# First gate item in plain form, sums of x moved behind it; bias of B1 asked for earlier; cache copies of group A later and denser

## The chip, the cores and the metric

One Trainium2 chip, all 8 of its NeuronCores, one program launched on all of them with different data. The metric is device time in microseconds of the slowest core, taken as the median over runs. In a profile, PE is TensorE, DVE is VectorE, ACT is ScalarE, POOL is GpSimd and SP is SyncE; L793 is line 793 of the kernel.

## What is computed

One inference step of a hybrid decoder layer, for a prompt (2 sequences of 8192 rows, model width 2048) and a sample group (128 sequences of 8 rows, with window caches). Cut to what matters here:

```
h   = x @ w_in + b_in            -> q, k, v, z_a of mixer A; q, k, v of B0, B1, B2; z_b; gates g_a, g_b
A   : causal window 128, 16 query heads, sink logits
B_g : windows (128, 512, 2048) with dilation (1, 4, 16), combined over g
y_a = o_a * silu(z_a);  y_b = o_b * silu(z_b)
m   = sigmoid(g_a) * (y_a @ w_br_a) + sigmoid(g_b) * (y_b @ w_br_b)
x   = LayerNorm(alpha * x + m @ w_out)
```

The outputs are also the last rows of rotated k and v of the prompt, and the sample caches moved on by 8 rows: nearly all of each cache (1 MB pieces of B2 and B1, 240 KB and 120 KB pieces of B0 and A) is only copied from one place in memory to another.

## The kernel before

Each core has 2048 prompt rows and 16 sample sequences. The program has three stages. The **attention stage** runs group after group: B2, B1, B0, A. `make_plan` cuts the projections into numbered pieces of 8 to 32 matmuls (B2 is pieces 0 to 99, B1 100 to 175, B0 176 to 279, A 280 to 433) and hangs every other step on a piece number with a priority: transposes, QK, exp, PV, loads, copies. Each engine walks the same list of steps and does its share, so the order on every engine is fixed by the plan. Step names: P and Z are projection pieces, W loads a quarter of a weight slot (L1376, queue of POOL), CL loads a piece of a sample cache (L1405, `cbk`, queue of POOL), CQ and CP use it (L752, L765), BIAS loads bias vectors (L1601, queue of SP; B1's at piece 96), FIN, FINL and FINY finish an attention unit (`nsum`, `dsum`, then `ytile` or `ya`; L1191 to L1222).

**Cache copies.** `act_attention` issues the memory-to-memory copies (L560) from ScalarE's queue, in group A only: from piece 290 up to 409, a big one at every piece divisible by 4 and a small one at every piece with remainder 2. What is left (50 big, 2 small) goes out in the gate stage, two or so per item.

**Gate stage.** The gates are 17 chunks of 128 columns over two halves of the rows, 32 items. An item is a 2 x 2 block product over two halves of the contraction and two blocks of 512 rows, done with 7 products instead of 8 (names M1 to M7, 8 matmuls of 128x512 each). This needs sums of x on VectorE (`dve_x`: X5, X2, X1, X7, X6, each 128x4096) and, per chunk, sums of weights (`dve_weights`: T1, D3, D4, T7, T6, each 128x1024, semaphore `cmb_rdy`), copies by ScalarE (L1000) and sums of the products by VectorE (L1263 to L1286), then the sigmoid in SBUF (L1003), the branch products MA1, MB1, MA2, MB2 (L816; 8 or 4 matmuls) and their multiplication with the gate (`dve_product`, L1308). GpSimd adds the two halves to `mo` (L1487). Later items also have a sample product S (L831 to L836).

The first item, q = 0, has an order of its own, HEAD. Its M3, M4, M5 and M2 are cut into halves of 4 matmuls (step G0, at pieces 434 to 441) and laid between the last QK and PV of attention, as filler; the sums they need are steps GW, GX and GW2 at pieces 430 to 438 in VectorE's list, between its own attention steps. M1, MB1, MB2, MA1, MA2, M7 and M6 follow once attention is over. MA1 waits for the last `ytile` (`y_done`). Items 1 and 2 (both halves of the rows, chunk 1) come next in the standard order M5, M2, M1, M3, M4, M7, M6, S, MA1, MB1, MA2, MB2. VectorE writes the weight sums of chunk 1 within item 0 and behind it.

**Output stage.** 68 blocks of 16 matmuls (L868) and the LayerNorm.

Of the kernel before, what the change touches and what calls it, by code (L numbers as in the profile page):

```python
# [73 lines left out]
def make_plan():  # L74
# [214 lines left out]
    for gi in (1, 2, 3):  # L289
        put(GROUPS[gi]["first_piece"] - 4, 9, op="BIAS", g=GROUPS[gi], t=GROUPS[gi]["tiles"][0])  # L290
# [27 lines left out]
def build_program():  # L318
# [49 lines left out]
    with top:  # L368
# [222 lines left out]
        HEAD = ["M3", "M4", "M5", "M2", "M1", "MB1", "MB2", "MA1", "MA2", "M7", "M6"]  # L591
        HEAD_BANK = dict(M3=0, M4=1, M5=2, M2=3, M1=4, MB1=6, MB2=7, MA1=5, MA2=4)
        n_full = n_copied = n_sum = n_sig = n_gated = n_m = n_mo = 0
        freed = {}
        for it in items:
            order, bank = (HEAD, HEAD_BANK) if it["q"] == 0 else (STD, STD_BANK)
            order = [x for x in order if x != "S" or it["samp"]]
            bank = dict(bank, M7=bank["M5"], M6=bank["M2"])
            it["order"], it["bank"] = order, {x: pg[bank[x]] for x in order}
            it["copied"] = {x: n_copied + i for i, x in enumerate(("M5", "M2", "M1"), 1)}  # L600
            n_copied += 3
            it["sum"] = {x: n_sum + i for i, x in enumerate(("C12", "F", "C21", "E", "C11", "C22"), 1)}
            n_sum += 6
            it["sig"] = {x: n_sig + i for i, x in enumerate(("C12", "C21", "C11", "C22", "SA", "SB"), 1)}
# [11 lines left out]
            done = dict(M5=(g_sum, it["sum"]["C11"]), M2=(g_sum, it["sum"]["C22"]), M1=(copied, it["copied"]["M1"]),  # L616
# [19 lines left out]
        def pe_attention(e):  # L636
            for st in steps:
# [41 lines left out]
                elif op == "G0":  # L679
                    it, nm = items[0], st["name"]  # L680
                    if st["half"] == 0:
                        if nm in ("M3", "M4"):
                            b = 0 if nm == "M3" else 1
                            e.wait_ge(acc_free[b], plan["use"][b])
                        elif nm == "M5":
                            e.wait_ge(tr_free, plan["count"]["tr"])
                        else:
                            e.wait_ge(c_fin, C_A)
                    pe_product(e, it, nm, 4 * st["half"], 4 * st["half"] + 4)
# [79 lines left out]
        def pe_product(e, it, nm, k0, k1):  # L769
# [3 lines left out]
            if k0 == 0:  # L773
                if it["free"].get(nm):
                    e.wait_ge(*it["free"][nm])
                if it["fresh"]:
                    if nm in ("M5", "M2"):
                        e.wait_ge(rawA_in[l % 2], 16 * (l // 2 + 1))
                    else:
                        e.wait_ge(cmb_rdy, 5 * l + ["M1", "M3", "M4", "M7", "M6"].index(nm) + 1)  # L780
                if it["q"] in (0, 2):
# [16 lines left out]
        def pe_branch(e, it, nm):  # L798
# [7 lines left out]
            if it["fresh"]:  # L806
                e.wait_ge(yw_in, 16 * (it["l"] + 1))
            if q == 0 and nm == "MA1":
# [30 lines left out]
        def pe_output(e):  # L839
            for it in items:  # L840
                for nm in it["order"]:
                    if it["q"] == 0 and nm in ("M3", "M4", "M5", "M2"):
                        continue
                    if it["q"] == 0 and nm == "M1":
                        e.wait_ge(exped, plan["count"]["u"])
# [62 lines left out]
        def act_attention(e):  # L908
# [79 lines left out]
        def act_output(e, big):  # L988
            for it in items:
                q, c, b = it["q"], it["c"], it["bank"]  # L990
                for _ in range(0 if not 2 <= it["l"] < 16 else 2 if it["p"] == 0 else 1 + (it["l"] % 3 > 0)):
                    if big:
                        bg_copy(e, big.pop(0))
                for nm, dst, old in (("M5", gB[0], "T1"), ("M2", gA[1], "T2"), ("M1", gA[0], "T1")):
                    e.wait_ge(g_full, it["full"][nm])
                    if q:
                        e.wait_ge(m_rdy, it["m_before"][old])
                    else:
# [868 lines left out]
```

## Time and profile before

| | |
|---|---|
| median of 3 runs | 1928.66 us (1919.76, 1928.66, 1943.69) |
| the profiled execution, its own time | 1918.98 us |
| its span, slowest core (core 1) | 1917.1 us |
| spans of cores 0 to 7 | 1885.1, 1917.1, 1915.4, 1885.7, 1885.1, 1915.5, 1911.2, 1882.0 us |
| PE busy on core 1 | 1815.9 us (95%) |
| DVE, ACT, POOL busy | 1035.2, 610.0, 568.9 us |

The span runs from the first to the last instruction of a core, and the time is 1.9 us above the slowest core's span. All rows are from this one execution. PE's busy time is modelled at its ends, so a share of 95% doesn't mean 95% of peak; idle time in front of an instruction stands in square brackets with what ended it.

### The profile page before, as it was taken

To read this page: it belongs to the slowest core of one execution; us is meant where nothing else is said; L and a number is where in the kernel's file an instruction comes from. 1 tells how busy PE (TensorE), PEld (TensorE's weight loads), DVE (VectorE), ACT (ScalarE), POOL (GpSimd) and SP (SyncE) were. 2 spreads that over 40 slices of the span, in tenths; PEclk is the share of its full clock that TensorE was granted. 3 is DMA by queue.
4 is the path that set the end of the run, shared out by engine and by line. 5 is a ranking of instruction groups with operands and counts; after the bars stand their busy time and mean duration, and the time that the engine had idled before them with its cause. 6 is when DMAs were issued, how large, how long until landed. Compare 5 with 4: busy or idle time off the path is not lost.

```text
span 1917.1 us, 34412 instructions; the slowest of 8 cores (1882.0 to 1917.1 us)
## 1 busy us (share of the span) xinstructions
PE 1815.9 (95%) x11498; PEld 943.5 (49%) x11498; DVE 1035.2 (54%) x1683; ACT 610.0 (32%) x928; POOL 568.9 (30%) x1206
## 2 busy tenths in 40 slices
PE   4899989999999988999998899999999999999997
PEld 1444444456665654656554444544454454434443
DVE  1445445554666535556667754444443444349877
ACT  0333332223544434555555322222222222100000
POOL 3565546654444432232232122121221212100000
PEclk9999999999999989999999999999999999999999
DMA  9998768998798899776743655475656557997722
GB/s 151 157 158 146 136 127 148 172 173 183 152 178 157 160 163 179 170 168 158 156 138 128 172 145 158 137 174 136 184 157 148 157 143 157 209 274 265 259 81 88
DMA packets 83722, 311.56 MB, mean 163 GB/s; under 512 B 22496, under 2 KB 36320, under 8 KB 74464
## 3 DMA queue, kind: packets, MB, share of 16 engines
q0 software_dynamic: 34848, 123.92, 40.3%
q10 hardware_dynamic: 3584, 89.27, 16.3%
q1 hardware_dynamic: 45120, 96.18, 15.4%
q8 instruction: 98, 1.61, 0.4%
q14 instruction: 72, 0.59, 0.1%
HBM read 388.80 MB, written 133.69 MB: 273 GB/s over the span
## 4 chain that ended last, share of the span: by engine, by line
PE 77%; DMA 11%; DVE 3%; ACT 3%; issue 3%; another core or an unknown queue 1%; POOL 1%; DVEq 0%; ACTq 0%; SPq 0%; POOLq 0%
PE p_acc L653 25%; PE p_g L793 15%; PE p_o L868 11%; PE p_g L816 7%; PE p_acc L675 6%; DMA yw<-wch 3%; DMA cbk<-ck_b 2%; DMA rawb<-wch 2%; PE p_g L831 2%; PE p_st L716 2%; PE p_tr L702 2%; DMA w<-w_za 1%; DMA xT<-xt 1%; DMA biasQ<-bias_b 1%
## 5 line engine op out<-in xcount | busy, mean ns | idle before, releaser
L653 PE MATMUL p_acc<-w,xT 128*128 128x512 bf16 (+1 forms) x2800 | 627.7, 372 | 34.0 <-DMA w<-w_b2kv 17.8
L653 PEld LDWEIGHTS p_acc<-w,xT 128*128 128x128 bf16 x2800 | 261.8, 98 | 299.0 <-issue 63.6
L868 PE MATMUL p_o<-wo,mT 128*128 128x512 bf16 x1088 | 237.7, 382 | 4.3 <-DVE hs L1334 4.3
L957 ACT ACTIVATE PT<-p_st 128x1024 bf16<-128x1024 f32 x165 | 168.1, 1019 | 217.4 <-PE p_st L716 109.1
L675 PE MATMUL p_acc<-xT,w 128*128 128x256 bf16 x1536 | 182.8, 275 | 0.0
L1090 DVE TENSOR_TENSOR PT<-PT,maskt 128x1024 bf16<-128x1024 bf16 x165 | 120.8, 733 | 113.1 <-ACT PT L957 109.8
L793 PE MATMUL p_g<-xx,ct 128*128 128x512 bf16 x768 | 176.2, 379 | 0.4 <-DVE gb_t L1308 0.3
L868 PEld LDWEIGHTS p_o<-wo,mT 128*128 128x128 bf16 x1088 | 107.0, 98 | 134.8 <-issue 8.1
L1487 POOL TENSOR_TENSOR mo<-ga_t,gb_t 128x512 bf16<-128x512 f32 x64 | 83.1, 1302 | 303.4 <-DVE gb_t L1308 268.6
L675 PEld LDWEIGHTS p_acc<-xT,w 128*128 128x128 bf16 x1536 | 147.3, 99 | 24.4 <-issue 6.2
L793 PEld LDWEIGHTS p_g<-xx,ct 128*128 128x128 bf16 x768 | 74.9, 98 | 92.0 <-issue 2.3
L1056 DVE TENSOR_TENSOR kvf<-p_acc,biasKV 128x512 f32<-128x512 f32 (+1 forms) x90 | 57.2, 636 | 111.7 <-PE p_acc L653 78.1
L793 PE MATMUL p_g<-xx,rawa 128*128 128x512 bf16 x512 | 117.3, 382 | 0.0
L793 PE MATMUL p_g<-xa,cd 128*128 128x512 bf16 x512 | 117.0, 381 | 0.0
L1263 DVE TENSOR_TENSOR gb_t<-p_g,gb_t 128x512 f32<-128x512 f32 x32 | 22.1, 691 | 173.9 <-PE p_g L793 173.9
L939 ACT ACTIVATE qT<-p_tr 128x512 bf16<-128x512 f32 x85 | 50.9, 599 | 142.6 <-PE p_tr L702 142.5
L1379 POOL DMA_DIRECT2D xT<-xt x73 | 40.9, 561 | 155.2 <-PE p_acc L653 140.3
L1056 DVE TENSOR_TENSOR qf<-p_acc,biasQ 128x512 f32<-128x512 f32 x85 | 58.5, 688 | 52.3 <-PE p_acc L653 48.9
L1420 POOL CAST qkb<-kvf 128x256 bf16<-128x256 f32 (+1 forms) x90 | 35.7, 397 | 159.9 <-PE p_tr L702 152.9
L793 PEld LDWEIGHTS p_g<-xx,rawa 128*128 128x128 bf16 x512 | 50.1, 98 | 61.2 <-issue 1.8
L793 PEld LDWEIGHTS p_g<-xa,cd 128*128 128x128 bf16 x512 | 50.0, 98 | 60.9 <-issue 1.4
L1334 DVE SCALAR_TENSOR_TENSOR hs<-hs,p_o 128x512 f32<-128x512 f32 x68 | 46.1, 678 | 57.1 <-DMA hs<-xo 32.1
(157 smaller groups left out, 2505.9 us busy)
## 6 DMA issues: line engine op xcount, KB each, us to landing
sst_b<-cache_b ACTq DMA_DIRECT2D x64, 1020.0 KB, 8.4
xT<-xt POOLq DMA_DIRECT2D x73, 512.0 KB, 10.4
hs<-xo SPq DMA_DIRECT2D x17, 1024.0 KB, 8.6
cbk<-ck_b POOLq DMA_DIRECT2D x16, 1024.0 KB, 10.9
y<-hs SPq DMA_DIRECT2D x16, 1024.0 KB, 8.6
sst_b<-cache_b ACTq DMA_DIRECT2D x16, 1008.0 KB, 7.9
xs<-xT SPq DMA_DIRECT2D x17, 512.0 KB, 8.7
xT<-xs SPq DMA_DIRECT2D x17, 512.0 KB, 8.8
```

The costliest lines, as they stand in the source:

```text
L653: mm = e.matmul(p_acc[st["bank"]][:, 0:st["w"]], lhsT=xT[n % 4][:, k, :], rhs=wslot[st["slot"]][:, k, 0:st["w"]], start=(k == 0), stop=(k ...
L675: mm = e.matmul(p_acc[st["bank"]][:, j * 256:(j + 1) * 256], lhsT=wslot[st["slot"]][:, k, cw * 128:(cw + 1) * 128], rhs=xall[:, s0:s0 + 2, ...
L793: mm = e.matmul(it["bank"][nm][:], lhsT=w[:, k, :], rhs=xp[p][src][:, :, k, :], start=(k == 0 and nm not in ("M7", "M6")), stop=(k == 7), ...
L816: mm = e.matmul(it["bank"][nm][:], lhsT=yw[:, k + (0 if a else 8), :], rhs=y, start=(k == 0), stop=(k == (7 if a else 3)))
L868: mm = e.matmul(po[b][:], lhsT=mT[n % 2][:, k, tl * 128:(tl + 1) * 128], rhs=wo[cg][:, k, :], start=(k == 0), stop=(k == 15))
L939: e.activation(out=qT[:, st["j0"] // 4, t["fi"] % 2], in_=p_tr[:].rearrange("p (a b) -> p a b", a=4), func=AF.Copy).then_inc(tr_free, 1)
L957: e.activation(out=PT[st["u"] % 2][:], in_=p_st[:], func=AF.Exp, scale=SCALE).then_inc(exped, 1)
L1056: e.tensor_tensor(out=dst, in0=p_acc[st["bank"]][:, 0:st["w"]], in1=bias, op=ALU.add).then_inc(acc_free[st["bank"]], 1)
L1090: e.tensor_tensor(out=pt, in0=pt, in1=m, op=ALU.mult).then_inc(masked, 1)
L1334: e.scalar_tensor_tensor(out=hc, in0=hc, scalar=ALPHA, in1=po[b][:], op0=ALU.mult, op1=ALU.add).then_inc(o_free, 1)
L1379: e.dma_start(out=xT[t["n"] % 4], in_=xt_d[t["ti"]]).then_inc(x_in[t["n"] % 4], 16)
L1487: e.tensor_tensor(out=mo[r % 3][:], in0=gA[i][:], in1=gB[i][:], op=ALU.add).then_inc(m_rdy, 1)
```

## The change

Three edits. First, the BIAS step of B1 moves from piece 96 to piece 40. Second, the copies of group A run from piece 318 (38 pieces into the group) to 409, a big one at every third piece and a small one at every third: 31 big ones and 31 small ones instead of 30 and 30. Third, item 0 is done in plain form: 8 products of 8 matmuls (C12, C21, C11, C22, two each, from x and the raw weights), all 64 matmuls laid into the tail of attention; no weight sums for chunk 0, no copies, no `dve_gates`; ScalarE takes the sigmoid from PSUM. The sums of x for the first half of the rows leave the tail: VectorE does X5, X2, X1, T1 of chunk 1, X7 and X6 behind the last `ytile`, then item 0's four multiplications, then D3, D4, T7 and T6. The load of `rawA` of chunk 1 no longer waits for weight sums, that of `rawB` waits for C12's products. Sums X5 and X2 of the second half move into item 1.

```diff
-        put(GROUPS[gi]["first_piece"] - 4, 9, op="BIAS", ...)
+        put(40 if gi == 1 else GROUPS[gi]["first_piece"] - 4, 9, op="BIAS", ...)
...
-        put(end_p + h, 2.7, op="G0", name=("M3", "M4", "M5", "M2")[h // 2], half=h % 2, t=tiles[-1])
+        put(end_p + h, 2.7, op="G0", part=h, t=tiles[-1])
-    put(end_p - 4, 2.6, op="GW", t=tiles[-1])
-    put(end_p - 2, 2.6, op="GX", nm="X5", t=tiles[-1])
-    put(end_p + 1, 2.6, op="GX", nm="X2", t=tiles[-1])
-    put(end_p + 2, 2.6, op="GW2", t=tiles[-1])
-    put(end_p + 4, 2.6, op="GX", nm="X1", t=tiles[-1])
...
-        HEAD = ["M3", "M4", "M5", "M2", "M1", "MB1", "MB2", "MA1", "MA2", "M7", "M6"]
+        HEAD_PARTS = [("C12", "A11", "B12"), ("C21", "A22", "B21"), ("C11", "X7", "B21"), ("C22", "X6", "B12"),
+                      ("C12", "X7", "B22"), ("C11", "A11", "B11"), ("C22", "A22", "B22"), ("C21", "X6", "B11")]
+        HEAD = [x for x, _, _ in HEAD_PARTS[4:]] + ["MB1", "MB2", "MA1", "MA2"]
...
+                    for k in range(8):
+                        mm = e.matmul(it["bank"][nm][:], lhsT=w[:, k, :], rhs=xp[0][src][:, :, k, :], start=(h < 4 and k == 0),
+                                      stop=(h >= 4 and k == 7), skip_group_check=True)
...
-                        e.wait_ge(cmb_rdy, 5 * l + ["M1", "M3", "M4", "M7", "M6"].index(nm) + 1)
+                        e.wait_ge(cmb_rdy, 5 * (l - 1) + ["M1", "M3", "M4", "M7", "M6"].index(nm) + 1)
...
-                    if a0 + 10 <= piece < a1 - 24:
-                        if piece % 4 == 0 and big:
+                    if a0 + 38 <= piece < a1 - 24:
+                        if piece % 3 == 0 and big:
...
-                        if piece % 4 == 2 and small:
+                        if piece % 3 == 1 and small:
...
+                if q == 0:
+                    for nm, v, col in (("C12", gB[0], 28), ("C11", gA[0], 12), ("C22", gB[1], 28), ("C21", gA[1], 12)):
+                        e.wait_ge(g_full, it["full"][nm])
+                        e.wait_ge(y_done, n_y)
+                        e.activation(out=v[:], in_=b[nm][:], func=AF.Sigmoid, bias=bfm[:, col + c:col + c + 1]).then_inc(sig_rdy, 1)
+                    continue
...
+            if q == 1:
+                for i in range(3):
+                    if n_st[i]:
+                        e.wait_ge(stored[i], 16 * n_st[i])
+                dve_x(e, 1, "X5")
...
+            if q == 1:
+                dve_x(e, 1, "X2")
...
         def dve_output(e):
+            it0, z_ = items[0], tiles[-1]["z"][1]
+            e.wait_ge(y_done, n_y)
+            e.wait_ge(roped, tiles[-1]["roped"])
+            dve_x(e, 0, "X5")
+            e.wait_ge(acc_full[z_["bank"]], z_["use"] + 1)
+            dve_x(e, 0, "X2")
+            dve_x(e, 0, "X1")
+            dve_weights(e, 1, "T1")
+            e.wait_ge(g_full, it0["full"]["C21"])
             dve_x(e, 0, "X7")
             dve_x(e, 0, "X6")
-            for it in items:
+            for nm, v, sg in (("MB1", gB[0], "C12"), ("MB2", gB[1], "C22"), ("MA1", gA[0], "C11"), ("MA2", gA[1], "C21")):
+                dve_product(e, it0, nm, v, sg)
+            for nm in ("D3", "D4", "T7", "T6"):
+                dve_weights(e, 1, nm)
+            for it in items[1:]:
                 dve_gates(e, it)
...
             e.wait_ge(cp_done, C_A)
-            e.wait_ge(cmb_rdy, 5)
-            load_raw(e, 1)
+            load_raw_a(e, 1)
+            e.wait_ge(g_full, items[0]["full"]["C12"])
+            load_raw_b(e, 1)
```

## Rows read from the trace of the kernel before

**Rows 1.** core and die spans: core, span, mean granted TensorE clock; three of the eight cores

```profile
core 1: 1917.1 us, clock 0.983
core 2: 1915.4 us, clock 0.985
core 3: 1885.7 us, clock 0.989
```

**Rows 2.** PE's waits on core 1: line, tile, releaser, total us, times, longest us

```profile
PE p_cu L752 <- DMA cbk<-ck_b: 10.6, 3, 7.7
PE p_acc L666 <- DMA w<-w_za: 8.3, 1, 8.3
PE p_ot L730 <- DVE nsum L1192: 4.1, 3, 2.8
```

**Rows 3.** PE's waits on core 2, same columns

```profile
PE p_g L831 <- DMA yw<-wch: 10.7, 5, 4.9
...
PE p_tr L702 <- DVE kT L1082: 7.2, 4, 6.7
```

**Rows 4.** PE timeline, core 1, start of B1: start, length, what, [idle before it]

```profile
264.02 0.58 PE L702 MATMUL p_tr<-maskt,qkb 128*128 128x128 bf16 x4 [7.39 <-DVE kT L1082]
264.40 3.31 PE L653 MATMUL p_acc<-w,xT 128*128 128x512 bf16 x8
```

**Rows 5.** VectorE timeline, core 1, same stretch

```profile
260.73 0.69 DVE L1056 TENSOR_TENSOR kvf<-p_acc,biasKV 128x512 f32<-128x512 f32 x1 [11.00 <-DMA biasQ<-bias_b]
```

**Rows 6.** DMA issues of core 1, 200 to 290 us: count, size, us to landing

```profile
biasQ<-bias_b SPq DMA_DIRECT2D x1, 256.0 KB, 21.8
```

**Rows 7.** PE timeline, core 1, group A, two landmarks

```profile
664.71 1.91 PE L653 MATMUL p_acc<-w,xT 128*128 128x256 bf16 x16 [0.99 <-DVE zTB L1076]
...
779.82 0.39 PE L711 MATMUL p_st<-qT,kT 64*128 64x512 bf16 x2 [0.23 <-ACT PT L957]
```

**Rows 8.** PE timeline, core 3, the same two landmarks

```profile
656.75 1.91 PE L653 MATMUL p_acc<-w,xT 128*128 128x256 bf16 x16 [0.99 <-DVE zTB L1076]
...
750.89 0.39 PE L711 MATMUL p_st<-qT,kT 64*128 64x512 bf16 x2 [0.24 <-ACT PT L957]
```

**Rows 9.** PE timeline, core 2, the same two landmarks

```profile
665.40 1.91 PE L653 MATMUL p_acc<-w,xT 128*128 128x256 bf16 x16 [0.99 <-DVE zTB L1076]
...
771.28 0.39 PE L711 MATMUL p_st<-qT,kT 64*128 64x512 bf16 x2 [0.24 <-ACT PT L957]
```

**Rows 10.** the eight loads of w_za at L1376, core 1: us from issue to landing

```profile
DMA to landing us min/median/max: 6.4/17.0/28.5
```

**Rows 11.** ScalarE timeline, core 1: the first cache copy of group A

```profile
680.50 0.64 ACTq L560 DMA_DIRECT2D sst_b<-cache_b  x1
```

**Rows 12.** DMA queues, core 1, 800 to 1000 us: packets, MB, share of 16 engines

```profile
q10 hardware_dynamic: 1263, 23.87, 49.0%
```

**Rows 13.** PE timeline, core 1, from attention into the gate items

```profile
1047.73 0.39 PE L711 MATMUL p_st<-qT,kT 64*128 64x512 bf16 x2 [3.20 <-ACT PT L957]
...
1077.81 3.62 PE L793 MATMUL p_g<-xx,rawa 128*128 128x512 bf16 x16
...
1092.62 0.61 PE L831 MATMUL p_g<-xs_t,rawa 128*128 128x128 bf16 x8 [2.57 <-DVE ga_t L1272]
...
1101.88 3.62 PE L793 MATMUL p_g<-xx,rawa 128*128 128x512 bf16 x16
```

**Rows 14.** VectorE timeline, core 1, same stretch

```profile
1070.02 0.69 DVE L1222 TENSOR_TENSOR ytile<-nsum,zTA 128x512 bf16<-128x512 f32 x1 [0.31 <-DVE nsum L1208]
1070.63 4.49 DVE L1252 TENSOR_TENSOR xx<-xa,xx 128x4096 bf16<-128x4096 bf16 x2
...
1077.43 0.68 DVE L1243 TENSOR_TENSOR ct<-rawa 128x1024 bf16<-128x1024 bf16 x1
...
1082.63 1.45 DVE L1243 TENSOR_TENSOR cd<-rawb,rawa 128x1024 bf16<-128x1024 bf16 x1
```

**Rows 15.** GpSimd timeline, core 1, same stretch

```profile
1082.27 2.94 POOL L1487 TENSOR_TENSOR mo<-ga_t,gb_t 128x512 bf16<-128x512 f32 x2 [24.94 <-DVE ga_t L1308]
```

More of the change, by code:

```diff
@@ L289, in make_plan @@
     for gi in (1, 2, 3):
-        put(GROUPS[gi]["first_piece"] - 4, 9, op="BIAS", g=GROUPS[gi], t=GROUPS[gi]["tiles"][0])
+        put(40 if gi == 1 else GROUPS[gi]["first_piece"] - 4, 9, op="BIAS", g=GROUPS[gi], t=GROUPS[gi]["tiles"][0])
     put(GROUPS[2]["first_piece"] + 12, 9, op="BIAS1", g=GROUPS[3], t=GROUPS[3]["tiles"][0])
@@ L590, in build_program @@
         STD_BANK = dict(M5=0, M2=1, M1=2, M3=3, M4=4, S=3, MA1=5, MB1=6, MA2=7, MB2=2)
[L591 to L592 removed]
+        HEAD_BANK = dict(C12=0, C21=1, C11=2, C22=3, MB1=6, MB2=7, MA1=5, MA2=4)
+        HEAD_PARTS = [("C12", "A11", "B12"), ("C21", "A22", "B21"), ("C11", "X7", "B21"), ("C22", "X6", "B12"),
+                      ("C12", "X7", "B22"), ("C11", "A11", "B11"), ("C22", "A22", "B22"), ("C21", "X6", "B11")]
+        HEAD = [x for x, _, _ in HEAD_PARTS[4:]] + ["MB1", "MB2", "MA1", "MA2"]
         n_full = n_copied = n_sum = n_sig = n_gated = n_m = n_mo = 0
@@ L597, in build_program @@
             order = [x for x in order if x != "S" or it["samp"]]
-            bank = dict(bank, M7=bank["M5"], M6=bank["M2"])
+            if it["q"]:
+                bank = dict(bank, M7=bank["M5"], M6=bank["M2"])
             it["order"], it["bank"] = order, {x: pg[bank[x]] for x in order}
[L600 to L604, printed above, removed]
+            if it["q"]:
+                it["copied"] = {x: n_copied + i for i, x in enumerate(("M5", "M2", "M1"), 1)}
+                n_copied += 3
+                it["sum"] = {x: n_sum + i for i, x in enumerate(("C12", "F", "C21", "E", "C11", "C22"), 1)}
+                n_sum += 6
+            it["sig"] = {x: n_sig + i for i, x in enumerate(("C12", "C21", "C11", "C22", "SA", "SB") if it["q"] else HEAD[0:4], 1)}
             n_sig += 6 if it["samp"] else 4
@@ L615, in build_program @@
             it["full"], it["free"] = {}, {}
-            done = dict(M5=(g_sum, it["sum"]["C11"]), M2=(g_sum, it["sum"]["C22"]), M1=(copied, it["copied"]["M1"]),
+            done = {x: (sig_rdy, it["sig"][x]) for x in HEAD[0:4]} if not it["q"] else dict(M5=(g_sum, it["sum"]["C11"]), M2=(g_sum, it["sum"]["C22"]), M1=(copied, it["copied"]["M1"]),
                         M3=(g_sum, it["sum"]["F"]), M4=(g_sum, it["sum"]["E"]))
@@ L679, in pe_attention @@
                 elif op == "G0":
[L680 to L689, printed above, removed]
+                    it, h = items[0], st["part"]
+                    nm, src, wt = HEAD_PARTS[h]
+                    if h == 0 or h == 1:
+                        e.wait_ge(acc_free[h], plan["use"][h])
+                    elif h == 2:
+                        e.wait_ge(tr_free, plan["count"]["tr"])
+                    elif h == 3:
+                        e.wait_ge(c_fin, C_A)
+                    e.wait_ge(raw_in(0, src), 16)
+                    e.wait_ge(rawA_in[0], 16)
+                    e.wait_ge(rawB_in, 16)
+                    w = {"B11": rawA[0][:, 0], "B22": rawA[0][:, 1], "B12": rawB[:, 0], "B21": rawB[:, 1]}[wt]
+                    for k in range(8):
+                        mm = e.matmul(it["bank"][nm][:], lhsT=w[:, k, :], rhs=xp[0][src][:, :, k, :], start=(h < 4 and k == 0),
+                                      stop=(h >= 4 and k == 7), skip_group_check=True)
+                    if h >= 4:
+                        mm.then_inc(g_full, 1)
                 elif op == "T":
@@ L807, in pe_branch @@
                 e.wait_ge(yw_in, 16 * (it["l"] + 1))
+            if q == 0 and nm[1] == "A":
+                e.wait_ge(exped, plan["count"]["u"])
             if q == 0 and nm == "MA1":
@@ L841, in pe_output @@
                 for nm in it["order"]:
-                    if it["q"] == 0 and nm in ("M3", "M4", "M5", "M2"):
+                    if it["q"] == 0 and nm in HEAD[0:4]:
                         continue
-                    if it["q"] == 0 and nm == "M1":
-                        e.wait_ge(exped, plan["count"]["u"])
                     if nm == "S":
@@ L1110, in dve_attention @@
                     op_.then_inc(c_fin, 1)
-                elif op == "GW":
-                    e.wait_ge(roped, tiles[-1]["roped"])
-                    for nm in ("T1", "D3", "D4"):
-                        dve_weights(e, 0, nm)
-                elif op == "GW2":
-                    for nm in ("T7", "T6"):
-                        dve_weights(e, 0, nm)
-                elif op == "GX":
-                    if st["nm"] == "X2":
-                        z_ = t["z"][1]
-                        e.wait_ge(acc_full[z_["bank"]], z_["use"] + 1)
-                    dve_x(e, 0, st["nm"])
                 elif op == "FIN":
```

52 lines of the change are left out of this document (17 added, 35 removed).

## Prediction, made before the changed kernel was run

> **What bounds the kernel now.** I read the spans of all cores first. They fall in two sets: cores 0, 3, 4 and 7 end near 1885 us, cores 1, 2, 5 and 6 near 1915, at a lower mean clock [rows 1]. The program is the same on all, so the slowest core's time has some 30 us that four cores show can be done without. Next I read what PE waits for on core 1 and core 2. Two waits stand out that are DMA in the end: `za` weights and sample cache pieces in group A, and `kT` behind VectorE [rows 2, 3]. The timelines then give their price as time, not as idle time.
>
> At the start of B1 PE sits idle 7.39 us; VectorE was stopped 11.00 us by `biasQ`, which took 21.8 us to land [rows 4 to 6]. The 8 matmuls behind the wait take 3.31 us, where 16 take 3.62 elsewhere [rows 4, 13], so they ran at the lower of the clock's two levels (1.2 GHz; a row at full clock is 2.4): another 1.5 us. I use 1.5 us as the price of a clock dip from here on. B1 costs core 1 8.9 us, and core 2, with a longest wait of 6.7 [rows 3], 8.2.
>
> In group A I take two landmarks, the same two instructions on three cores. Core 1 needs 779.82 - 664.71 = 115.1 us, core 3 needs 750.89 - 656.75 = 94.1, core 2 needs 771.28 - 665.40 = 105.9 [rows 7 to 9]. The excess is 21.0 us on core 1 and 11.7 on core 2. Of core 1's, 8.3 is the wait for `w_za` and 7.7 one wait for `cbk` [rows 2], the rest dips and small waits.
>
> Outside these, core 2 also pays 10.7 us in the gate stage for `yw` (the wait before S) [rows 3], which the change doesn't touch.
>
> **Part 1, bias earlier.** The two small loads are issued at piece 40, about 56 pieces ahead of before, where nobody needs them, and their target columns aren't used by B2. SP's queue issues two DMAs in between its stores; nothing waits behind them for a semaphore. 0.5 MB more for the DMA engines near 110 us hides behind the slack of the x loads. Gain 8.9 us on core 1, 8.2 on core 2, 0 on core 3. Bounds: 0 if another load of that moment is just as late, 8.9 at most. I take all of it, because core 3 runs the same stretch with no wait there.
>
> **Part 2, copies later.** The first copy goes out at 680.50 us [rows 11]; the last `w_za` load was issued at 681 and landed 28.5 us later, against a median of 17.0 [rows 10], and PE wanted it 8.3 us sooner [rows 2]. From 800 to 1000 us the copies' queue moved 23.87 MB in 49.0% of 200 us [rows 12]: 4.1 us of all 16 engines per MB. By the plan's pace (a copy at every second piece, big and small in turn, a piece some 5 us long there) two big and three small pieces had been issued by 709 us, some 2.7 MB or 11 us of engine time. Without them the last load lands about 10 us sooner, 1 to 2 us before PE asks. The wait of 7.7 us falls at the 14th or 15th copy, still ahead of piece 318, with some 9 MB copied by then, so it goes too. Gain: 21.0 us on core 1, 11.7 on core 2, 0 on core 3. Bounds: half of that, if only one of the two waits goes, and all of it.
>
> Behind piece 318 the copies are 4/3 as dense: their share rises from 49% to 65% of the engines. x tiles and A's cache pieces are asked for several tiles ahead, so I let that cost nothing; the last two pairs of B0's `cbk` are issued just behind piece 318 with a lead of 11 pieces. Bounds 0 and 7.7 (the same kind of wait as it stood before). I take 0.
>
> **Part 3, the first item.** Removed: 56 matmuls of seven products, 5 weight sums, three copies, six sums. Added: 64 matmuls, so 8 more at 0.22 us (16 in 3.62 [rows 13]): +1.8 us of PE work. Now where it lies. Before, the tail from 1047.73 us to the last `ytile` (1070.02 + 0.69 = 1070.71) held 32 filler matmuls and waits on `nsum` of 4.1 us in all [rows 2, 13, 14]. After, it holds 64: +7.0 us, minus the 4.1 of waits, minus the dip that follows the longest of them (1.5). The last `ytile` comes 1.4 us later. M1 used to run while VectorE finished; now PE idles there, which costs nothing. The wait of 3.20 us for the exp stays, as its chain runs through ScalarE's sigmoid of the last Z piece.
>
> Behind `ytile` VectorE becomes the bound. Its list: X5, X2, X1, X7, X6 at 2.2 us each (two in 4.49), T1 0.6, four products of 0.6 (a 128x512 operation shows 0.69 with its overlap), D3: 11.2 + 0.6 + 2.4 + 0.6 = 14.8 us [rows 14]. D3 runs beside GpSimd's two additions; before, such a sum took 1.45 us there instead of 0.68 [rows 14, 15], so 15.6. PE in that time has MA1 and MA2 of item 0 and M5, M2, M1 of item 1: 40 matmuls, 8.8 us. Then M3 needs D3. PE waits 15.6 - 8.8 = 6.8 us, a wait that wasn't there, with a dip of 1.5 behind it. Then come M3, M4, M7, M6 (32 matmuls, 7.0), S (2.5 without a dip: 9.26 us from 1092.62 to 1101.88, less 24 matmuls of 5.3 and a dip of 1.5) and 24 branch matmuls, 5.3. Item 2 starts at 15.6 + 1.5 + 7.0 + 2.5 + 5.3 = 31.9 us behind the last `ytile`. Before it was 1101.88 - 1070.71 = 31.2 [rows 13]; the 2.57 us in front of S is gone, and with it a dip. So +0.7.
>
> The sum for the head is 1.4 + 0.7 = 2.1 us slower on every core. Bounds: -3 (no dip in either stretch) and +6 (D4 to T6 late as well, and two dips more).
>
> The Trainium skill ("SBUF — State Buffer", SBUF: two separate sides) calls the port pair of DVE and GpSimd an exclusive lock, held for a whole instruction against a VectorE operation with two SBUF inputs. By that D3 would wait out both additions, 2.94 us [rows 15], and the head would cost 2.1 us more than by the 0.8 that the row shows.
>
> **The sum.** Core 1: 1917.1 - 8.9 - 21.0 + 2.1 = 1889.3. Core 3: 1885.7 + 2.1 = 1887.8. Core 2: 1915.4 - 8.2 - 11.7 + 2.1 = 1897.6. So core 2 becomes the slowest, by its `yw` waits, and the time is 1897.6 + 1.9 = 1899.5 against 1918.98 of the profiled run, -19.5 us. That run lies 9.7 us below the median of 1928.66. If the difference is in the waits that go, it goes with them; if not, it comes on top. I add a quarter of it, 2.5, as an estimate: **1902 us**, 1.4% below the median of before.
>
> **The rivals.**
>
> *Half of A's waits stay.* For it: w_za's loads took 17.0 us in the median [rows 10], and most of them were issued before any copy, so these cores' DMA is full by itself. Against: the late ones are those that met copies. Core 1 keeps about 10.5: 1899.8, near core 2's 1897.6 + 5.9 = 1903.5; with the time around it and the 2.5, 1908. Chance 0.2.
>
> *All waits go, `yw`'s on core 2 too, and the head is no slower.* Then all cores end like core 3: 1885.7 + 1.9 = 1887.6, less up to 3 for the head: 1886. For it: core 1 has shorter `yw` waits than core 2, so those are chance. Chance 0.18.
>
> *The waits only move.* The copies fill the engines behind piece 318 and PE meets the same `cbk` waits there, B1's gain stays on cores where core 2 isn't the bound, and the head costs its 6: about 1919, no change. The share of 65% [rows 12] speaks against. Chance 0.1.
>
> *Slower.* The last `cbk` pairs of B0 and the x tiles come late on every core behind piece 318, as the copies' queue is never empty for 230 us. It decides once such waits pass the 20 us that the other parts give back; with 35 us of them, 4 or 5 waits of the 7.7 kind, the time is about 1935. For it only the denser pace; against it, that at 49% [rows 12] there was not one such wait behind 800 us. Chance 0.04.
>
> **Chances and range.** The forecast has 0.48, the others as given. A measurement of this kernel tells some 2% from no change, 38 us. Faster by that needs a time under 1890: nearly all of the second rival (0.18), and 0.04 of the forecast: 0.22. Slower: 0.04. Within 2%: 0.74. The range from 1886 to 1921 holds all cases but the slower one and the ends of the others.
>
> **What would show it.** Right: `biasQ` lands before 150 us and no wait on `kT` at B1; no wait on `w_za` and none over 2 us on `cbk` before piece 318; the stretch between A's landmarks is 94 to 96 us on all cores; a wait of 6 to 7 us in front of M3 of item 1 for D3, with VectorE busy without a gap from `ytile` to D3, and no wait in front of S. Wrong: cores 1 and 2 still 10 us or more behind core 3 at the second landmark, new waits on `cbk` behind it, or M3 without a wait.

## The result, and the profile after

The changed kernel took 1948.34 us in the median of 14 runs, the kernel before 1924.07 us in 14 runs beside it. The ratio is 1.014, with a 95% interval of 1.0112 to 1.0167: 1.4% slower. I had forecast 1902 us, 1.4% faster, and both sign and range were wrong. In some executions the cores of one die run longer at a lower clock: ratios leave these out, and of the traces used here only that of the copies alone is from one.

The profiled execution took 1956.45 us. The core view comes first, as it did before (columns as in [rows 1]). The slowest core gained 37.4 us on [rows 1] (the medians lie 24.3 apart: this execution lies above its median and the one before below), and all eight moved, also those that had ended near 1885 us.

```profile
core 0: 1928.0 us, clock 0.979
core 1: 1954.5 us, clock 0.976
core 2: 1927.9 us, clock 0.979
core 3: 1938.7 us, clock 0.978
core 4: 1943.8 us, clock 0.978
core 5: 1930.9 us, clock 0.980
core 6: 1934.3 us, clock 0.978
core 7: 1948.3 us, clock 0.976
```

To find the stretch, I take the two landmarks of group A used before and a third: the QK behind the last 3.2 us wait for an exp, at the end of attention [rows 13]. These are PE's rows on core 1 of the changed kernel (line numbers have moved by 6 to 8).

```profile
661.02 1.91 PE L652 MATMUL p_acc<-w,xT 128*128 128x256 bf16 x16 [0.99 <-DVE zTB L1085]
...
755.61 0.39 PE L717 MATMUL p_st<-qT,kT 64*128 64x512 bf16 x2 [0.69 <-ACT PT L963]
...
1082.23 0.39 PE L717 MATMUL p_st<-qT,kT 64*128 64x512 bf16 x2 [3.19 <-ACT PT L963]
```

| core 1, us | start to A | A to landmark 2 | landmark 2 to last QK | last QK to end | span |
|---|---|---|---|---|---|
| before | 664.7 | 115.1 | 267.9 | 869.4 | 1917.1 |
| after | 661.0 | 94.6 | 326.6 | 872.3 | 1954.5 |
| difference | -3.7 | -20.5 | +58.7 | +2.9 | +37.4 |

The stretch that the change was to shorten did shorten as forecast, and the head costs about what I worked out. But the stretch behind it, for which I had put down nothing, costs 58.7 us on this core. On the eight cores it rose from 268 us to between 309.1 and 326.6.

What PE waits for on core 1 (columns as in [rows 2]). `w_za` is gone from the list and so is the 7.4 us wait for `kT` at the start of B1 [rows 4]. A line that did not stand among PE's long waits is now first. With `cbk` it makes 56.8 us, of which 54.1 lie in the stretch that grew by 58.7.

```profile
PE p_cu L758 <- DVE sampDA L1118: 40.8, 4, 21.3
...
PE p_cu L758 <- DMA cbk<-ck_b: 16.0, 3, 10.9
...
PE p_g L799 <- DVE cd L1240: 6.3, 1, 6.3
```

VectorE is named there, but it was itself held up. Its own timeline, core 1, shows what stopped it just ahead of PE's two longest waits:

```profile
905.49 0.69 DVE L1219 TENSOR_TENSOR ytile<-nsum,zTA 128x512 bf16<-128x512 f32 x1 [24.56 <-DMA ya_s<-ytile]
...
1009.21 0.69 DVE L1219 TENSOR_TENSOR ytile<-nsum,zTA 128x512 bf16<-128x512 f32 x1 [18.93 <-DMA ya_s<-ytile]
```

PE, same core, the three longest waits of the stretch:

```profile
795.49 0.21 PE L758 MATMUL p_cu<-qbd,cbk 128*128 128x32 bf16 x2 [10.94 <-DMA cbk<-ck_b]
...
908.07 0.27 PE L758 MATMUL p_cu<-qbd,cbk 128*128 128x64 bf16 x2 [21.27 <-DVE sampDA L1118]
...
1010.89 0.26 PE L758 MATMUL p_cu<-qbd,cbk 128*128 128x64 bf16 x2 [17.47 <-DVE sampDA L1118]
```

So the chain is: VectorE may not write `ytile` before the store that last read that buffer has landed; `sampDA` stands behind `ytile` in VectorE's list; the sample step CQ needs `sampDA`; and PE works in order. The store that held VectorE until 905.49 was issued from SP's queue at 840.11 us, the only one in the stretch of this view (L1584, 830 to 850 us):

```profile
L1584 SPq DMA_DIRECT2D ya_s<-ytile x1: 519/519/519, 840.1 to 840.1; - x1
...
  DVE ytile L1219: 24.6, 1
...
DMA to landing us min/median/max: 65.3/65.3/65.3
```

A store of 128 KB took 65.3 us. All eight cores have two such waits of VectorE behind `ya_s`, 23.8 to 44.0 us in all. The DMA view of the stretch 740 to 1000 us, first after, then before (first the queues as in [rows 12], then issues with count, KB each, median us to landing):

```profile
q10 hardware_dynamic: 1870, 36.80, 73.2%
q1 hardware_dynamic: 5350, 5.24, 9.2%
...
sst_b<-cache_b ACTq DMA_DIRECT2D x30, 1020.0 KB, 15.3
xT<-xs SPq DMA_DIRECT2D x10, 512.0 KB, 44.3
...
ya_s<-ytile SPq DMA_DIRECT2D x9, 128.0 KB, 18.4
cbk<-ck_a POOLq DMA_DIRECT2D x16, 64.0 KB, 28.9
```

```profile
q10 hardware_dynamic: 1632, 31.58, 50.7%
...
q1 hardware_dynamic: 7915, 7.29, 10.0%
...
sst_b<-cache_b ACTq DMA_DIRECT2D x25, 1020.0 KB, 8.7
xT<-xs SPq DMA_DIRECT2D x10, 512.0 KB, 7.7
...
ya_s<-ytile SPq DMA_DIRECT2D x12, 128.0 KB, 7.3
cbk<-ck_a POOLq DMA_DIRECT2D x16, 64.0 KB, 4.6
```

The copies moved 17% more bytes and took 44% more of the engines. A copy itself lands in 15.3 us instead of 8.7, but x tiles and A's cache pieces take six times as long. Small transfers pay most for the copies' pace, the copies less. The engines had little left: in the table by stretches, 840 to 908 us (PE, PEld, DVE, ACT, POOL busy; granted clock; DMA share; GB/s), after and then before:

```profile
840.00:908.00 68.00, 46.12 (x330) 26.62 (x328) 28.11 (x64) 25.77 (x42) 11.80 (x26) 0.88 0.92 164
```

```profile
840.00:908.00 68.00, 67.32 (x503) 40.96 (x501) 41.96 (x93) 36.24 (x61) 21.51 (x44) 1.00 0.68 150
```

A DMA share of 0.92 instead of 0.68 brought 9% more bytes per second, and PE did 330 matmuls in place of 503.

The same view over shorter stretches shows how the late store moved. q10 is the copies' queue, q1 that of SP, q0 that of GpSimd; the columns are again packets, MB and share. First 869 to 877 us of the changed kernel, core 1, with copies under way, then 900 to 908, when the copies' queue had almost nothing:

```profile
q10 hardware_dynamic: 65, 1.29, 93.7%
q0 software_dynamic: 66, 0.03, 6.7%
q1 hardware_dynamic: 66, 0.02, 1.6%
```

```profile
q1 hardware_dynamic: 1309, 1.22, 57.9%
...
q10 hardware_dynamic: 45, 0.12, 5.4%
```

With copies under way the three queues get the same number of packets, whatever their size: 64 to 66 each in every 8 us from 861 to 893. In this trace a big copy is 16 packets of 65,280 bytes, 5.6 us each in the median (4.4 us before), while a store of `ytile` is 512 packets of 256 bytes. As an estimate from these counts, 512 packets at 66 in 8 us take 62 us; the store took 65.3. Without copies the same queue did 1309 packets in 8 us.

### The profile page after: what moved, and what is told of

Same layout as the page of the kernel before. It is cut to its first block, busy times and chain, and to the rows that moved or that the text cites. A ratio compares the mean times of both kernels' runs of the same rounds, so it can differ in the third digit from the quotient of the medians.

```text
span 1954.5 us, 34416 instructions; the slowest of 8 cores (1927.9 to 1954.5 us)
## 1 busy us (share of the span) xinstructions
PE 1819.4 (93%) x11506; PEld 944.7 (48%) x11506; DVE 1028.6 (53%) x1672; ACT 608.7 (31%) x925; POOL 567.9 (29%) x1206
## 3 DMA queue, kind: packets, MB, share of 16 engines
q1 hardware_dynamic: 45120, 96.18, 15.3%
## 4 chain that ended last, share of the span: by engine, by line
PE 78%; DMA 11%; ACT 3%; DVE 3%; another core or an unknown queue 2%; issue 2%; POOL 1%; DVEq 0%; ACTq 0%; POOLq 0%; SPq 0%
PE p_acc L652 26%; PE p_g L799 16%; PE p_o L874 10%; PE p_g L824 8%; PE p_acc L674 6%; DMA hs<-xo 2%; DMA xT<-xt 2%; DMA cbk<-ck_b 2%; PE p_tr L708 2%; PE p_st L722 2%; DMA yw<-wch 2%; PE p_g L839 1%; DMA w<-w_b2kv 1%; PE p_ot L741 1%
## 5 line engine op out<-in xcount | busy, mean ns | idle before, releaser
L799 PE MATMUL p_g<-xx,ct 128*128 128x512 bf16 x744 | 170.7, 379 | 1.3 <-DVE ct L1240 0.6
L1065 DVE TENSOR_TENSOR kvf<-p_acc,biasKV 128x512 f32<-128x512 f32 (+1 forms) x90 | 57.2, 636 | 110.6 <-PE p_acc L652 84.3
L799 PE MATMUL p_g<-xx,rawa 128*128 128x512 bf16 x496 | 112.1, 379 | 0.6 <-DVE ga_t L1278 0.6
L1012 ACT ACTIVATE ga_t<-ga_t,bfm_sb 128x512 f32<-128x512 f32 x62 | 44.8, 722 | 103.9 <-DVE ga_t L1266 69.1
## 6 DMA issues: line engine op xcount, KB each, us to landing
cbk<-ck_b POOLq DMA_DIRECT2D x16, 1024.0 KB, 10.5
```

Source lines behind the costliest of these rows:

```text
L799: mm = e.matmul(it["bank"][nm][:], lhsT=w[:, k, :], rhs=xp[p][src][:, :, k, :], start=(k == 0 and nm not in ("M7", "M6")), stop=(k == 7), ...
L1012: e.activation(out=v[:], in_=v[:], func=AF.Sigmoid, bias=bfm[:, col + c:col + c + 1]).then_inc(sig_rdy, 1)
L1065: e.tensor_tensor(out=dst, in0=p_acc[st["bank"]][:, 0:st["w"]], in1=bias, op=ALU.add).then_inc(acc_free[st["bank"]], 1)
```

## The experiments

Landmarks are the same as above. "Second stretch" is landmark 2 to the last QK, 268 us on every core before. My theory at this point: the pace of the copies (every third piece) fills the DMA engines and delays small transfers. Rivals: the cost comes from the later start, from the new head, or from the earlier bias.

**One part at a time.** Copies alone, on the kernel before:

```diff
-                    if a0 + 10 <= piece < a1 - 24:
-                        if piece % 4 == 0 and big:
+                    if a0 + 38 <= piece < a1 - 24:
+                        if piece % 3 == 0 and big:
...
-                        if piece % 4 == 2 and small:
+                        if piece % 3 == 1 and small:
```

> The kernel before with the copies' edit alone (from piece 318, every third piece). Theory 1, the copies fill the DMA engines and starve the other queues: slower than before by 1.0 to 2.0%, the copies' queue at 70 to 75% of the engines from 800 to 1000 us, x tiles of A landing after 35 us or more (7.0 before), and a wait of VectorE for a store of ytile of 10 us or more on most cores. Theory 2, the loss comes from the head or the bias: within 0.3% of before or faster by up to 1%, as the waits for w_za and cbk ahead of piece 318 go.

Measured: 1.0165 [1.0114, 1.0215]. Its A stretch was 94.6 us on every core, its second stretch 315.7 to 329.5 on the six cores that have the third landmark, its copies' share 72.1% and its x tiles landed in 45.3 us, much as in the changed kernel. This edit alone carries the whole loss.

Bias alone:

```diff
-        put(GROUPS[gi]["first_piece"] - 4, 9, op="BIAS", g=GROUPS[gi], t=GROUPS[gi]["tiles"][0])
+        put(40 if gi == 1 else GROUPS[gi]["first_piece"] - 4, 9, op="BIAS", g=GROUPS[gi], t=GROUPS[gi]["tiles"][0])
```

> The kernel before with the bias edit alone (piece 40 in place of 96). Theory 1, the early loads only push an x tile back: the wait at the start of B1 goes from the cores that had it (7.4 us idle on core 1), a wait of 2 to 6 us for xT appears near 150 us on four or more cores, and the time is within 0.4% of before. Theory 2, the forecast's: no new wait, faster by up to 0.4%, with core 1's and 2's spans 8 us shorter.

Measured: 0.9986 [0.997, 1.0001], no difference that shows. The waits for `kT` (7.4 us on core 1, 6.7 on core 2) are 0.2 at most on every core, so the edit does what it says. Yet near 150 us cores 0, 3, 4 and 7 now wait 2.9 to 5.2 us for an x tile, where before only core 5 did, for 1.6; core 3 has 9.9 us of such waits in all, where it had 5.4. And the slow set of cores in A changed: cores 0, 3, 4 and 7 took 116.1 to 119.6 us, cores 1, 2, 5 and 6 took 94.1, the opposite of the kernel before. PE's waits on core 3 of this kernel:

```profile
PE p_acc L653 <- DMA xT<-xt: 9.9, 3, 4.4
...
PE p_tr L702 <- DVE kT L1082: 0.6, 3, 0.2
```

The head alone, that is the changed kernel with old copies and old bias:

```diff
-                    if a0 + 38 <= piece < a1 - 24:
-                        if piece % 3 == 0 and big:
+                    if a0 + 10 <= piece < a1 - 24:
+                        if piece % 4 == 0 and big:
...
-                        if piece % 3 == 1 and small:
+                        if piece % 4 == 2 and small:
```

> The changed kernel with the old copies and the old bias, so the head alone. Theory 1: item 0 in plain form costs 2 to 4 us on every core, slower by 0.1 to 0.2%; a wait for D3 of 6.3 us in front of M3 of item 1; 57 to 58 us from the QK behind the exp to item 2, where before had 54.2 on core 1. Rival: the later reads of rawA and rawB, or the x sums beside GpSimd, cost 10 us or more, so that the head carries a good part of the 1.4%.

Measured: 1.0001 [0.998, 1.0022]. The head neither costs nor gives anything that a measurement can tell.

**Pace or start?** The later start with the old pace. As this leaves copies over, the gate stage takes three instead of two at some items:

```diff
-                    if a0 + 10 <= piece < a1 - 24:
+                    if a0 + 38 <= piece < a1 - 24:
...
-                for _ in range(0 if not 2 <= it["l"] < 16 else 2 if it["p"] == 0 else 1 + (it["l"] % 3 > 0)):
+                for _ in range(0 if not 2 <= it["l"] < 16 else 3 if it["p"] == 0 else 1 + (it["l"] % 3 > 0)):
```

> The kernel before with copies from piece 318 but at the old pace (every fourth piece), the rest in the gate stage, three at the first item of a chunk in place of two. Theory 1, the pace and not the start is what costs: the waits for w_za and cbk at the start of A are gone on all cores, no wait for ytile's store over 3 us, faster than before by 0.3 to 1.2%. Theory 2, any later start collides with the second half of A or the gate stage: same or slower, with waits for yw above 15 us on the slowest core.

Measured: 1.0172 [1.0152, 1.0191], slower, but for another reason. Group A is clean on all eight cores (94.1 and 268.0 us). The loss lies behind it: from the last QK to the end 920 to 929 us in place of 864 to 876. PE on core 3 waits 13 times for the weights of S, the same kind of wait as [rows 3]:

```profile
PE p_g L831 <- DMA yw<-wch: 45.8, 13, 7.3
```

So the later start does no harm in A, and what it leaves for the gate stage, with a third copy per item, does. The next kernel keeps the late start and the old pace and lets the window run to the end of A instead:

```diff
-                    if a0 + 10 <= piece < a1 - 24:
+                    if a0 + 38 <= piece < a1:
```

> The kernel before with the copies' window in group A shifted whole: pieces 320 to 432 at the old pace, 29 big ones in place of 30, nothing else touched, so the gate stage keeps its 51. Theory 1, the pace costs and the later start gains: the stretch between A's landmarks 94 us on all eight cores, the next one (to the QK behind the exp) 268 us, no core above 1905 us, faster by 0.7 to 1.4%. Theory 2, a later start only hands the copies' traffic to the next stage: the last copies meet the x and rawA loads at the switch, that stage grows by 10 us or more, same time.

Measured: 0.9921 [0.9896, 0.9947], faster than the kernel before. A takes 94.1 and 268.1 us on every core. What it gives back lies at the end: 874 to 881 us from the last QK on, where it was 864 to 876, with one wait of 10.1 to 12.5 us for `mT` on every core, which no core had before.

The other half of the pair keeps the early start and takes the dense pace:

```diff
-                        if piece % 4 == 0 and big:
+                        if piece % 3 == 0 and big:
...
-                        if piece % 4 == 2 and small:
+                        if piece % 3 == 1 and small:
```

> The kernel before with the denser pace and the old start: copies from piece 290 to 409, every third piece. Theory 1, the pace is the cause: the second stretch of A grows from 268 us to 300 or more on all cores, slower by 1% or more although the gate stage has 10 copies less. Theory 2, the pace costs only together with the later start: 268 us stays, time within 0.5%.

Measured: 1.0243 [1.0157, 1.0328]. A stretch 122.8 to 128.3 us, second stretch 294.4 to 310.1. So pace costs, wherever it starts; and with the early start it also costs in front of landmark 2.

**Bytes or packets?** The copies' queue moves 19.7 KB per packet on average in the changed kernel (36.80 MB in 1870), SP's queue 0.98 KB (5.24 MB in 5350). Both kernels here are the kernel before with the changed kernel's window and pace, and the edit below on top. First, the same bytes, each copy cut into two transfers of column halves:

```diff
-            e.dma_start(out=sst[nm][s, r0 - 8:r0 - 8 + n, :], in_=cache[nm][s, r0:r0 + n, :]).then_inc(bg_done, 16)
+            w = 128 if nm == "A" else 256
+            for h in range(2):
+                cs = slice(w * h, w * h + w)
+                e.dma_start(out=sst[nm][s, r0 - 8:r0 - 8 + n, cs], in_=cache[nm][s, r0:r0 + n, cs]).then_inc(bg_done, 16)
```

> The kernel before with the changed window (318, every third piece), and each copy cut into two DMAs of half a row's columns, so the same bytes at the same pace in short packets (1 KB runs in place of packets of 19 KB on average). Theory 1a, the other queues' packets wait behind the copies' long packets: x tiles of A land in under 20 us (44 us in the changed kernel), the waits for ytile's store are gone, though the copies take more engine time each. Theory 1b, it is only the engines' full load: with more engine time per copy the waits of A grow, x tiles above 44 us, slower than with long packets.

Measured: 1.0356 [1.0295, 1.0417]. Its DMA view, core 1, 740 to 1000 us:

```profile
q10 hardware_dynamic: 36787, 34.60, 60.0%
...
xT<-xs SPq DMA_DIRECT2D x10, 512.0 KB, 12.8
...
ya_s<-ytile SPq DMA_DIRECT2D x9, 128.0 KB, 10.3
```

With packets of 0.94 KB on average and 6% less bytes, an x tile lands in 12.8 us instead of 44.3, and VectorE no longer waits for the store. This fits small transfers standing behind large packets, but by itself it doesn't show it: the DMA share of all queues also fell, from 0.90 to 0.83, and the window of 306 to 425 below has 0.83 with large packets and lands an x tile in 8.6 us. What shows the turns packet by packet is the equal counts of the three queues above. The kernel is slower all the same. Its second stretch is 319.0 to 324.5 us, and PE's longest waits there are now for ScalarE's exp (21.0 us on core 1) and for VectorE's `zTA` (18.8), while ScalarE stands 68.8 us behind its own issues. ScalarE's timeline, core 1:

```profile
805.41 3.92 ACTq L563 DMA_DIRECT2D sst_b<-cache_b  x2
809.48 0.84 ACT L899 ACTIVATE biasKV<-p_acc,nbfm 128x256 f32<-128x256 f32 x2 [3.46 <-issue]
```

Here two transfers of 510 KB took 3.92 us to issue. The median issue of this kernel is 0.84 us and the longest 10.5, against a median of 0.52 and a longest of 1.6 in the kernel before, and there are twice as many. What the smaller packets gave, the issues took. Second, the same number of packets, but only the first half of each copy's rows is copied, so each packet is half as long; the rest of the cache rows is left out:

```diff
-            e.dma_start(out=sst[nm][s, r0 - 8:r0 - 8 + n, :], in_=cache[nm][s, r0:r0 + n, :]).then_inc(bg_done, 16)
+            m = n // 2
+            e.dma_start(out=sst[nm][s, r0 - 8:r0 - 8 + m, :], in_=cache[nm][s, r0:r0 + m, :]).then_inc(bg_done, 16)
```

> The kernel before with the changed window (318, every third piece) and half of the rows of each copy (the other half of the cache rows is left out of the output): same number and order of DMAs, half of their bytes. Both forms of theory 1: the copies' queue falls to about 35% of the engines, the second stretch of A is 268 us on all cores, no wait for ytile's store, and all cores end under 1895 us. Rival, the number or order of the DMAs on ScalarE's queue costs: the waits in A stay at 30 us or more.

Measured: 0.9849 [0.978, 0.9917]. Share of the copies' queue 25.3% (I had expected 35), x tiles in 6.8 us, 94.6 and 268 us on all cores. In A it issues as many transfers, at the same pieces, as the copies' edit alone, so that kernel's loss there comes from the time that the copies take on the DMA engines and not from issuing them. As both bytes and packet length are halved, it doesn't part these two. Its ratio also holds what the gate stage gains from half the bytes.

**A better window.** Old pace, and a window from piece 306 to 425, later than before but not up to the end:

```diff
-                    if a0 + 10 <= piece < a1 - 24:
+                    if a0 + 26 <= piece < a1 - 8:
```

> The kernel before with the copies' window in group A shifted by 16 pieces, to 306 up to 425, at the old pace: 30 big ones, gate stage untouched. By theory 1 the first copy of either core of a pair then goes out behind the last load of w_za that PE still wants, and the last one ahead of the switch: 94 and 268 us in A on all cores, the rest 867 to 872 us (875 to 881 with the window to 432), faster than before by 0.8 to 1.5%. Rival: the 12 us wait for mT in the output stage was chance, and the start at 306 still meets cbk: same as with the window to 432.

Measured: 0.9856 [0.9823, 0.9889], the fastest kernel of this study that copies everything, 1.44% under the kernel before. Its cores end between 1884.3 and 1896.9 us, and none in a slow set. DMA view (core 1, 740 to 1000 us):

```profile
q10 hardware_dynamic: 1744, 33.12, 61.9%
...
xT<-xs SPq DMA_DIRECT2D x10, 512.0 KB, 8.6
...
ya_s<-ytile SPq DMA_DIRECT2D x12, 128.0 KB, 8.7
cbk<-ck_a POOLq DMA_DIRECT2D x16, 64.0 KB, 5.4
```

A takes 94.1 and 268.4 us on every core, the end 862 to 870. It moves 33.12 MB in the 260 us against the changed kernel's 36.80, and lands an x tile in a fifth of the time.

| core 1, 740 to 1000 us | copies, MB | share | us per MB | x tile lands, us | second stretch, all cores, us |
|---|---|---|---|---|---|
| half of the rows | 19.08 | 25.3% | 3.4 | 6.8 | 268 |
| before | 31.58 | 50.7% | 4.2 | 7.7 | 268 |
| old pace, piece 318 to the end | 33.49 | 58.7% | 4.6 | 8.4 | 268 |
| old pace, piece 306 to 425 | 33.12 | 61.9% | 4.9 | 8.6 | 268 |
| dense from piece 290 | 36.20 | 69.2% | 5.0 | 23.4 | 294 to 310 |
| changed kernel | 36.80 | 73.2% | 5.2 | 44.3 | 309 to 327 |
| old pace, piece 318 to 409 | 28.82 | 49.3% | 4.4 | 12.1 | 268 |
| changed window, column halves | 34.60 | 60.0% | 4.5 | 12.8 | 319 to 325, by ScalarE |

(us per MB is share times 260 us by the MB.) With large packets and a share up to 62% an x tile lands in 7 to 12 us and the second stretch stays at 268. From 69% on, both have left that ground.

**The head again.** In the changed kernel PE waits 6.3 us for D3. Here D3 and D4 are done ahead of X7 and X6; copies and bias are the old ones:

```diff
             dve_weights(e, 1, "T1")
+            dve_weights(e, 1, "D3")
+            dve_weights(e, 1, "D4")
...
-            for nm in ("D3", "D4", "T7", "T6"):
+            for nm in ("T7", "T6"):
```

> The head alone as before, but with D3 and D4 of chunk 1 directly behind T1, ahead of X7 and X6. Theory: the 6.3 us wait in front of M3 goes, M7 then waits some 1 to 3 us for T7 instead; from the last ytile to item 2 some 29 to 30 us where the changed head has 33.2. Slower than the kernel before by at most 0.1%. Rival: rawB of chunk 1, asked for behind C12, lands after T1, and VectorE stands 3 us or more for it, with X7 and X6 late behind it.

Measured: 1.0021 [0.999, 1.0053]. The wait in front of M3 is gone, and a wait of 4.50 us stands one product later, in front of M4 (PE, core 1):

```profile
1079.65 1.89 PE L799 MATMUL p_g<-xa,cd 128*128 128x512 bf16 x8
1086.04 3.57 PE L799 MATMUL p_g<-xa,cd 128*128 128x512 bf16 x8 [4.50 <-DVE ga_t L1301]
```

M4 takes the PSUM bank of item 0's MA2, which VectorE frees with its last multiplication, and the two sums pushed ahead have made that later. From the last `ytile` (1070.07) to item 2 (1101.34) it is 31.3 us on core 1, against 32.8 on core 1 of the changed kernel. I had expected 29 to 30. Over the eight cores the gain is gone: from the last QK to item 2 it is 54.8 to 59.8 us, in the mean 57.0, against 57.2 in the kernel with the head alone.

The same head with the window of 318 to the end, old bias (beside the edit above, against the changed kernel):

```diff
-                    if a0 + 38 <= piece < a1 - 24:
-                        if piece % 3 == 0 and big:
+                    if a0 + 38 <= piece < a1:
+                        if piece % 4 == 0 and big:
```

> Both kept: the window 320 to 432 at the old pace and the head with D3 and D4 early; bias as before. Sum of the two: faster than before by 0.7 to 1.0%, within 0.2% of the shift alone.

Measured: 0.9932 [0.9901, 0.9963], the same as that window alone (0.9921).

All of it, the changed kernel with the window 306 to 425 at the old pace and D3 and D4 ahead (bias early):

```diff
-                    if a0 + 38 <= piece < a1 - 24:
-                        if piece % 3 == 0 and big:
+                    if a0 + 26 <= piece < a1 - 8:
+                        if piece % 4 == 0 and big:
```

> The changed kernel with the window 306 to 425 at the old pace in place of the denser one, its early bias, and D3 and D4 early. If the three parts add up: faster than the kernel before by 1.0 to 1.6%, and 2.3% or more faster than the changed kernel.

Measured: 0.9883 [0.9851, 0.9915], the 1.0 to 1.6% that were expected. This is within the error of the copies' window alone (0.9856). New head and early bias add nothing that these runs can tell from zero.

## Why the prediction was wrong

**The step that failed** is the last paragraph of part 2: "x tiles and A's cache pieces are asked for several tiles ahead, so I let that cost nothing", at a share of 65%. Three things in it were off.

The share over the 200 us of [rows 12] was 76.5%, not 65% (73.2% over 740 to 1000). I had scaled 49% by 4/3 at a fixed 4.1 us per MB. The bytes rose by less than 4/3, to 29.06 MB, but at 5.3 us per MB. Over 740 to 1000 us it was 3.4 us per MB at half the bytes, 4.2 before and 5.2 after: the busy share grows faster than the bytes.

I had taken the lead of the loads as cover without comparing it with a landing time. It covered 8 to 12 us and did not cover 44, as the table shows. The pairs of `cbk` just behind piece 318, which I had bounded by 7.7 us and taken at 0, came late on every core: their longest wait is 9.0 to 11.3 us.

And I priced only loads. The worst wait was for a store of 128 KB whose buffer has two copies, on SP's queue beside the x tiles. I had bounded the cost of that paragraph by one wait of 7.7 us. The true term was 41 to 59 us per core. My "slower" rival named this mechanism (the copies' queue is never empty) with `cbk` and x tiles late, worked it out at 1935 and had a chance of 0.04. What spoke against it was the absence of waits at 49%, which says nothing of 73%. It should have had the chance that an unknown past a row's reach deserves.

What makes a small transfer late is its number of packets. With copies under way it gets one packet's turn for each of theirs: 64 to 66 packets of every queue in 8 us, from 861 to 893 us, and the store of 512 packets took 65.3 us. The Trainium skill ("DMA: Bandwidth & Descriptors", Queues, rings and completion order) has this as a rule: each DMA engine goes round its queues packet by packet and drains a whole packet before it switches. The trace agrees in that stretch. It also shows where the turns stop mattering: from 900 us on, with the copies' queue nearly empty, SP's queue did 1309 packets in 8 us. Before, a store of the same 512 packets landed in 7.3 us in the median. The count isn't the whole of it: an x tile is 128 packets of 4,096 bytes and two are asked for together, so the same rate gives, as an estimate, 31 us for both, where the median of one was 44.3. How much of the landing time hangs on packet length and how much on the engines' load no kernel here separates.

**Copies away from `w_za`: right in size, wrong in reach.** The waits on `w_za` and the 7.7 us wait on `cbk` ahead of piece 318 are gone (one on `cbk` of 2.3 to 4.9 us stays on each core just ahead of A; core 1 had one of 2.7 there before), and the stretch is 94.6 us on all cores, within the forecast 94 to 96. The gains of 21.0 and 11.7 us were right for cores 1 and 2. They were real time too: the window of piece 306 to 425, which keeps them and leaves the pace alone, is 1.44% faster. That this is about what I had forecast for the whole change is chance: the forecast had 8 us of the bias in it, which never came.

**Bias: the step's gain was not the kernel's.** `biasQ` is asked for early and lands in 20.1 us, where nobody waits, and the wait for `kT` is gone. But in the changed kernel the latest core reaches group A at 666.31 us, against 666.29 before. I had taken 8.9 us on core 1 because core 3 runs that stretch with no such wait. What I missed is that the cores' lags trade places: without the wait, others wait for x tiles near 150 us (core 7 for 5.9 us in the changed kernel, where before only core 5 did, for 1.6 us), and the time is that of the slowest. My own lower bound of 0, "if another load of that moment is just as late", was what came.

**Head: right in kind, and within its bounds.** Forecast +2.1 us; from the last QK to item 2 it is 57.5 us on core 1 against 54.2 before, +3.3, and +2.0 to +5.7 over the eight cores. The head alone measures 1.0001 [0.998, 1.0022]. The new wait stands where it was put and is 6.3 us against 6.8; no wait is left in front of item 1's S. PE and then VectorE, core 0 of the changed kernel:

```profile
1102.34 6.23 PE L799 MATMUL p_g<-xa,cd 128*128 128x512 bf16 x16 [6.27 <-DVE cd L1240]
```

```profile
1098.25 1.28 DVE L1301 TENSOR_TENSOR gb_t<-p_g,gb_t 128x512 f32<-128x512 f32 x2
1099.45 1.27 DVE L1301 TENSOR_TENSOR ga_t<-p_g,ga_t 128x512 f32<-128x512 f32 x2
1100.65 3.11 DVE L1240 TENSOR_TENSOR cd<-rawb,rawa 128x1024 bf16<-128x1024 bf16 x2
1103.68 1.28 DVE L1240 TENSOR_TENSOR ct<-rawb,rawa 128x1024 bf16<-128x1024 bf16 x2
```

Two terms were undersized: the dip behind the wait took 6.23 us for 16 matmuls where 3.62 is usual [rows 13], 2.6 and not 1.5; and D3 with D4 took 3.11 us beside GpSimd's additions against 1.28 for the pair without them, 1.8 more where I had charged 0.8. By the exclusive lock of the Trainium skill ("SBUF — State Buffer", SBUF: two separate sides) it would be up to 2.94 more. The row lies between the two. In the kernel with D3 and D4 ahead, T7 and T6 stand in that place and take 3.12 us: the price belongs to the place, not to the sum.

## What to carry to other kernels

A background transfer in large packets was free here only while its queue left gaps between pieces: ask for the landing times of the small transfers beside it at the new pace, loads and stores, count their packets, and set the landing times against the buffers' lead. Where a row stops at a share of 49%, a share above that is an unknown with both ends open, not a cost of zero. And a wait taken from the core that is slowest today counts only as far as the next slowest core's lag, so read the arrival of all cores at a common landmark.

## What was not expected of the hardware

The stall in front of landmark 2 follows pairs of cores. In four kernels whose copies start at piece 290 at the old pace (before, bias alone, head alone, head with D3 and D4 ahead), each of the pairs (0, 1), (2, 3), (4, 5) and (6, 7) has exactly one core with 105.9 to 119.7 us and one with about 94 us: 16 pairs of 16, and it is always the one that arrives at A later. Before, core 0 arrives at 655.91 and takes 94.1, core 1 at 664.71 and takes 115.1; with the early bias core 1 arrives at 657.42 and takes 94.1, core 0 at 666.01 and takes 116.4. My reading, which no run isolates, is that the first core's copies meet the second's `w_za` loads in memory that both share. The Trainium skill ("HBM Reference", Specifications (TRN2)) says that two cores of a domain share its bandwidth. Kernels whose copies start at piece 306 or 318 at the old pace have the stall on none.

The DMA engines' busy share and what they move part ways near the top: core 1, 740 to 1000 us, by the table of stretches, moved 165 GB/s at a share of 0.72 before, 167 at 0.83 with the window of 306 to 425 and 169 at 0.90 in the changed kernel. PE's busy time in these 260 us was 244.80, 251.22 and 210.90 us. A share of 0.83 cost PE nothing, one of 0.90 cost it 40 us.

Issuing from ScalarE depends on the transfer's shape: a median of 0.84 us and up to 10.5 us for a copy in column halves, 0.52 us and up to 1.6 for one of whole rows.
